# Projecting a raw memory and applying its norm at eviction, with the token norm inside the keys' stage

**Profiler page.** The page is one execution under the profiler, slowest core; times in us unless marked ns, Lnnn a source line. Parts: engine busy times, 40 slices in busy tenths (PEclk is TensorE's granted clock), DMA queues, the critical chain, the costliest instruction groups (busy, mean ns, idle before and its releaser), DMA issues.

```text
span 3233.4 us, 54045 instructions
## 1 busy us (share of the span) xinstructions
PE 3016.3 (93%) x21026; PEld 2785.2 (86%) x21026; DVE 2006.9 (62%) x2971; ACT 1363.3 (42%) x1825; POOL 256.2 (8%) x294
## 2 busy tenths in 40 slices
PE   5999998999666999999899999999999999999999
PEld 4799998867565898999799999999999888777887
DVE  4445886754132333653579996777774677777776
ACT  3343332354232333333334444777774444444444
POOL 1000001001000000100001111101100011111110
PEclk8999999989888999999899999999999999999999
DMA  4467878335445697977578778888888799999995
GB/s 161 162 229 273 281 270 190 119 117 196 166 166 188 264 379 259 345 272 259 183 261 293 271 279 297 302 320 318 319 321 286 279 344 339 328 325 336 336 354 189
DMA packets 227188, 854.95 MB, mean 264 GB/s; under 512 B 24768, under 2 KB 47312, under 8 KB 205104
## 3 DMA queue, kind: packets, MB, share of 16 engines
q1 hardware_dynamic: 182336, 563.68, 49.8%
q0 software_dynamic: 27088, 246.09, 21.3%
q10 hardware_dynamic: 17568, 42.48, 3.5%
HBM read 800.44 MB, written 139.26 MB: 291 GB/s over the span
## 4 chain that ended last, share of the span: by engine, by line
PE 76%; DMA 9%; DVE 8%; ACT 4%; issue 2%; DVEq 1%; SPq 0%; ACTq 0%; POOL 0%
PE ps L1547 18%; PE ps L1548 18%; PE ps L1549 18%; DMA raw<-in_v_rows 5%; PE ps L2029 4%; PE ps L2030 4%; PE ps L2031 4%; DVE w_lo L930 3%; PE ps L1994 2%; ACT w_hi L628 2%; DMA raw<-in_w_gate_oproj 2%; DMA raw<-in_w_proj 1%; PE ps L1647 1%; PE ps L1719 1%; PE ps L1582 1%
## 5 line engine op out<-in xcount | busy, mean ns | idle before, releaser
L930 DVE TENSOR_TENSOR w_lo<-raw,w_hi 128x1024 fp32r<-128x1024 f32 x864 | 1056.9, 1224 | 1020.2 <-ACT w_hi L628 1013.0
L628 ACT ACTIVATE w_hi<-raw 128x1024 fp32r<-128x1024 f32 x864 | 912.6, 1059 | 1518.6 <-PE ps L1549 900.0
L1547 PE MATMUL ps<-xs_hi,w_hi 128*128 128x320 f32 (+1 forms) x4672 | 1410.8, 302 | 47.8 <-ACT hb L670 11.8
L1548 PE MATMUL ps<-xs_lo,w_hi 128*128 128x320 f32 (+1 forms) x4672 | 1394.4, 298 | 0.0
L1549 PE MATMUL ps<-xs_hi,w_lo 128*128 128x320 f32 (+1 forms) x4672 | 1393.8, 298 | 0.0
L1547 PEld LDWEIGHTS ps<-xs_hi,w_hi 128*128 128x128 f32 x4672 | 893.7, 191 | 66.8 <-issue 43.7
L1548 PEld LDWEIGHTS ps<-xs_lo,w_hi 128*128 128x128 f32 x4672 | 894.1, 191 | 1.1
L1549 PEld LDWEIGHTS ps<-xs_hi,w_lo 128*128 128x128 f32 x4672 | 893.2, 191 | 0.0
L2029 PE MATMUL ps<-w_hi,cf_hi 128*128 128x512 f32 x1024 | 401.8, 392 | 10.8 <-DVE cf_lo L1500 10.6
L2031 PE MATMUL ps<-w_hi,cf_lo 128*128 128x512 f32 x1024 | 402.7, 393 | 0.0
L2030 PE MATMUL ps<-w_lo,cf_hi 128*128 128x512 f32 x1024 | 402.4, 393 | 0.0
(11 more groups left out here) (295 smaller groups left out, 1901.7 us busy)
## 6 DMA issues: line engine op xcount, KB each, us to landing
raw<-in_w_u SPq DMA_DIRECT2D x256, 512.0 KB, 4.7
raw<-in_v_rows SPq DMA_DIRECT2D x256, 512.0 KB, 6.4
raw<-in_w_gate_oproj SPq DMA_DIRECT2D x136, 512.0 KB, 5.6
raw<-in_w_proj SPq DMA_DIRECT2D x120, 512.0 KB, 4.6
o_sw_k<-in_sw_k POOLq DMA_DIRECT2D x32, 1020.0 KB, 7.2
o_sw_v<-in_sw_v POOLq DMA_DIRECT2D x32, 1020.0 KB, 7.1
kv<-in_k_units SPq DMA_DIRECT2D x104, 256.0 KB, 6.5
kv<-in_v_units SPq DMA_DIRECT2D x104, 256.0 KB, 7.1
```

What stands on the lines that cost most here:

```text
L628: A(w_hi[:, s, :], raw[:, s, :], ACT.Copy).then_inc(hi_done, 1)
L930: TT(w_lo[:, s, :], raw[:, s, :], w_hi[:, s, :].bitcast(F32), ALU.subtract).then_inc(lo_done, 1)
L1547: pe.matmul(out, a_hi, b_hi, start=start, stop=False)
L1548: pe.matmul(out, a_hi, b_lo, start=False, stop=False)
```

**Starting point.**

| | us |
|---|---|
| median of 3 runs | 3236.42 (3231.67 to 3237.03) |
| the profiled execution | 3235.01 |
| its span in the profile | 3233.4 |
| TensorE matmul busy | 3016.3 (93%) |
| VectorE busy | 2006.9 (62%) |
| ScalarE busy | 1363.3 (42%) |
| mean granted TensorE clock | 0.965 of full speed |

**Reference program.**

```python
def rmsnorm(x, g):
    y = x * lax.rsqrt(jnp.mean(x * x, axis=-1, keepdims=True) + EPS)
    return y * g

def memory_kv(mem, mem_norm_g, w_k, w_v, k_g):      # mem: 256 x 2048
    mn = rmsnorm(mem, mem_norm_g)
    k = rmsnorm((mn @ w_k).reshape(B, N_MEM, MEM_H, MEM_HD), k_g)     # w_k: 2048 x 1024
    v = (mn @ w_v).reshape(B, N_MEM, MEM_H, MEM_HD)                   # w_v: 2048 x 1024
    return k, v

def layer(x, ...):
    xn = rmsnorm(x, norm1_g)
    hcat = xn @ w_in
    ...
```

**Change tried.** The memory is loaded in four parts, with the first weight blocks between them. ScalarE and VectorE split memory times gain, without the norm's factor, into buffers of their own (`mx_hi`, `mx_lo`). The sums of the memory's squares run between the first key tiles, and each key tile is multiplied by the reciprocal root when it leaves PSUM. For the values, whose rows are the memory tokens, the factor is turned by two TensorE transposes and applied per partition. The squares, the root and the scaling of the tokens move into the keys' stage, and the tokens' split into the values' stage, as `xs_hi` and `xs_lo` no longer hold the memory. Key tiles rotate over four banks of PSUM instead of two. The parameters are loaded by a queue of ScalarE's, and GpSimd's loads of the convolution's state wait until the values have ended, since `mx_lo` lies where that state goes.

```diff
--- before.py
+++ after.py
@@ -183,8 +183,11 @@
 
         x_raw = sb("x_raw", [P, KT, NT], scope=low)
         m_raw = sb("m_raw", [P, KT, NM], scope=low)
-        sq4 = sb("sq4", [P, 4, NT], scope=low)
+        sq4 = sb("sq4", [P, 2, 4, NT], scope=low)
+        rms_m = sb("rms_m", [P, 2, NM], scope=low)
         rms_x = sb("rms_x", [P, 2, NT], scope=low)
+        rms_col = sb("rms_col", [P, 2], scope=low)
+        mx_hi = sb("mx_hi", [P, KT, NM], F32R, scope=low)
         low.close()
         low = ExitStack()
 
@@ -195,6 +198,9 @@
         mv = sb("mv", [P, 2, MH * MD], scope=high)
         rms_c = sb("rms_c", [P, 2, NT], scope=high)
         PW, SWD = NP + CW - 1, NS + CW - 1
+        ex = ExitStack()
+        mx_lo = sb("mx_lo", [P, KT, NM], F32R, scope=ex)
+        ex.close()
         ex = ExitStack()
         ue = sb("ue", [P, CT, PW + NB * SWD], scope=ex)
         sig = sb("sig", [P, NT], scope=ex)
@@ -297,7 +303,9 @@
         gd_d = scratch("gd_d", [NP // 32, P, PK * 32])
 
 
-        m_loaded, x_loaded, const_loaded = sem("m_loaded"), sem("x_loaded"), sem("const_loaded")
+        m_loaded = [sem(f"m_loaded{i}") for i in range(4)]
+        x_loaded, const_loaded, prm_loaded = sem("x_loaded"), sem("const_loaded"), sem("prm_loaded")
+        m_hi_done, m_lo_done, m_root, r_turned_m = sem("m_hi_done"), sem("m_lo_done"), sem("m_root"), sem("r_turned_m")
         raw_loaded = [sem(f"raw_loaded{i}") for i in range(4)]
         hi_done, lo_done, w_released = sem("hi_done"), sem("lo_done"), sem("w_released")
 
@@ -414,10 +422,15 @@
                 for r in range(4):
                     load(src, r, Place(base + r))
 
-            sp.dma_start(m_raw[:], a["memT"]).then_inc(m_loaded, 16)
+            for c in range(4):
+                sp.dma_start(m_raw[:, 4 * c:4 * c + 4, :], a["memT"][:, 4 * c:4 * c + 4, :]).then_inc(m_loaded[c], 16)
+                if c in (0, 2):
+                    load(a["w_memk"], c // 2, Place(MEMK0 + c // 2))
+            for r in range(2, 4):
+                load(a["w_memk"], r, Place(MEMK0 + r))
             sp.dma_start(x_raw[:], a["xT"]).then_inc(x_loaded, 16)
-            for name, base, blocks in (("w_memk", MEMK0, MEMK_BLOCKS), ("w_memv", MEMV0, MEMV_BLOCKS),
-                                       ("w_proj", PROJ0, PROJ_BLOCKS)):
+            rest_of_stage(a["w_memk"], MEMK0, MEMK_BLOCKS)
+            for name, base, blocks in (("w_memv", MEMV0, MEMV_BLOCKS), ("w_proj", PROJ0, PROJ_BLOCKS)):
                 first_of_stage(a[name], base)
                 rest_of_stage(a[name], base, blocks)
 
@@ -505,9 +518,10 @@
 
         @block.gpsimd
         def _(pool):
-            for dst, name in ((ident, "ident"), (iota, "iota"), (iota16, "iota16"), (slope, "slope"), (prm, "params")):
+            for dst, name in ((ident, "ident"), (iota, "iota"), (iota16, "iota16"), (slope, "slope")):
                 pool.dma_start(dst[:], a[name]).then_inc(const_loaded, 16)
 
+            pool.wait_ge(w_released, MEMV0 + MEMV_BLOCKS)
             for ct in range(CT):
                 pool.dma_start(ue[:, ct, PW:].rearrange("p (b w) -> p b w", b=NB)[:, :, 0:CW - 1],
                                a["conv_state"][:, ct]).then_inc(conv_prev_loaded, 16)
@@ -627,32 +641,55 @@
                     act.wait_ge(w_released, n.value(plus=-3))
                 A(w_hi[:, s, :], raw[:, s, :], ACT.Copy).then_inc(hi_done, 1)
 
-            def width_norm(src, cols, k, sq, root, bank):
-
-                for c in range(4):
-                    if c:
-                        act.wait_ge(sq_summed, 4 * k + c)
-                    A(sq[:, :, 0:cols], src[:, 4 * c:4 * c + 4, :], ACT.Square).then_inc(sq_done, 1)
-                act.wait_ge(sq_summed, 4 * k + 4)
-                A(root[:, 0, 0:cols], ps[:, bank, 0:cols], ACT.Sqrt, bias=EPS, scale=1.0 / D).then_inc(rooted, 1)
-
+            def square(n, src, cols):
+
+                if n >= 2:
+                    act.wait_ge(sq_summed, n - 1)
+                A(sq4[:, n % 2, :, 0:cols], src[:, n % 4 * 4:n % 4 * 4 + 4, :], ACT.Square).then_inc(sq_done, 1)
+
+            def memory_hi(c):
+
+                act.wait_ge(m_loaded[c], 16)
+                for k in range(4 * c, 4 * c + 4):
+                    last = A(mx_hi[:, k, :], m_raw[:, k, :], ACT.Identity, scale=gm[:, k:k + 1])
+                last.then_inc(m_hi_done, 1)
+
+            act.dma_start(prm[:], a["params"]).then_inc(prm_loaded, 16)
+            act.sem_inc(xs_hi_done, 1)
             act.sem_inc(g_spread, 2)
-            act.wait_ge(m_loaded, 16)
-            width_norm(m_raw, NM, 0, sq4, rms_x, 2)
-            act.wait_ge(normed, 1)
-            A(xs_hi[:, :, 0:NM], m_raw[:], ACT.Copy).then_inc(xs_hi_done, 1)
-            for n in range(4):
-                split_hi(Place(n))
-            act.wait_ge(x_loaded, 16)
-            width_norm(x_raw, NT, 1, sq4, rms_x, 3)
-
-            with act.Fori(0, (MEMK_BLOCKS + MEMV_BLOCKS) // 4) as i:
-                for r in range(4):
-                    split_hi(Place(4 + r, (4, i)))
-            act.wait_ge(w_released, PROJ0)
-            act.wait_ge(normed, 2)
-            A(xs_hi[:, 0:8, :], x_raw[:, 0:8, :], ACT.Copy).then_inc(x_hi_half, 1)
-            A(xs_hi[:, 8:16, :], x_raw[:, 8:16, :], ACT.Copy).then_inc(xs_hi_done, 1)
+            act.wait_ge(prm_loaded, 16)
+            memory_hi(0)
+            split_hi(Place(0))
+            memory_hi(1)
+            split_hi(Place(1))
+            memory_hi(2)
+            memory_hi(3)
+            split_hi(Place(2))
+            split_hi(Place(3))
+            for t in range(MEMK_BLOCKS // 2):
+                if t < 2:
+                    square(2 * t, m_raw, NM)
+                    square(2 * t + 1, m_raw, NM)
+                if t == 2:
+                    act.wait_ge(sq_summed, 4)
+                    A(rms_m[:, 0, :], ps[:, 2, 0:NM], ACT.Sqrt, bias=EPS, scale=1.0 / D).then_inc(m_root, 1)
+                split_hi(Place(2 * t + 4))
+                if t in (2, 4):
+                    if t == 2:
+                        act.wait_ge(x_loaded, 16)
+                    square(t + 2, x_raw, NT)
+                    square(t + 3, x_raw, NT)
+                if t == 6:
+                    act.wait_ge(sq_summed, 8)
+                    A(rms_x[:, 0, :], ps[:, 3, 0:NT], ACT.Sqrt, bias=EPS, scale=1.0 / D).then_inc(rooted, 2)
+                split_hi(Place(2 * t + 5))
+            for r in range(MEMV_BLOCKS):
+                split_hi(Place(MEMV0 + 4 + r))
+                if r == 2:
+                    act.wait_ge(normed, 2)
+                    A(xs_hi[:, 0:8, :], x_raw[:, 0:8, :], ACT.Copy).then_inc(x_hi_half, 1)
+                if r == 5:
+                    A(xs_hi[:, 8:16, :], x_raw[:, 8:16, :], ACT.Copy).then_inc(xs_hi_done, 1)
 
             with act.Fori(0, CT // 2) as i:
                 for u in range(2):
@@ -941,42 +978,71 @@
 
             dve.sem_inc(bank_free, 2)
             dve.sem_inc(o_taken, 2)
+            dve.sem_inc(xs_lo_done, 1)
+            dve.sem_inc(normed, 1)
+            dve.memset(ps[:, 4:8, :], 0.0)
             dve.memset(ones[:], 1.0).then_inc(dve_set, 1)
-            dve.memset(ps[:, 4:8, :], 0.0)
+            dve.wait_ge(prm_loaded, 16)
+
+            def memory_lo(c):
+
+                dve.wait_ge(m_hi_done, c + 1)
+                for k in range(4 * c, 4 * c + 4):
+                    last = STT(out=mx_lo[:, k, :], in0=m_raw[:, k, :], scalar=gm[:, k:k + 1],
+                               in1=mx_hi[:, k, :].bitcast(F32), op0=ALU.mult, op1=ALU.subtract)
+                last.then_inc(m_lo_done, 1)
+
+            def keep_key(t):
+
+                ended(Place(MEMK0 + 2 * t + 1))
+                TT(mk[:, t, :], ps[:, (0, 1, 6, 7)[t % 4], 0:NM], rms_m[:, 1, :], ALU.mult).then_inc(bank_free, 1)
+
+            memory_lo(0)
+            split_lo(Place(0))
+            memory_lo(1)
+            split_lo(Place(1))
+            memory_lo(2)
+            memory_lo(3)
+            split_lo(Place(2))
+            split_lo(Place(3))
+            for t in range(MEMK_BLOCKS // 2):
+                split_lo(Place(2 * t + 4))
+                if t == 2:
+                    dve.wait_ge(m_root, 1)
+                    dve.reciprocal(rms_m[:, 1, :], rms_m[:, 0, :]).then_inc(m_root, 1)
+                    dve.drain()
+                    keep_key(0)
+                    keep_key(1)
+                if t == 6:
+                    dve.wait_ge(rooted, 2)
+                    dve.reciprocal(rms_x[:, 1, :], rms_x[:, 0, :])
+                    dve.drain()
+                    scale_by_norm(x_raw, x_raw, g1, rms_x, NT, 0, 6)
+                split_lo(Place(2 * t + 5))
+                if t == 3:
+                    dve.wait_ge(r_turned_m, 1)
+                    dve.tensor_copy(rms_col[:], strided(ps[:, 5, :], 0, [[P, 2]]))
+                if t >= 2:
+                    keep_key(t)
+                if t == 7:
+                    scale_by_norm(x_raw, x_raw, g1, rms_x, NT, 6, 10).then_inc(normed, 1)
```

(96 more changed lines are left out.)

**Estimate beforehand.** TensorE was taken to bound the kernel nearly everywhere except its start. Starting 47 us earlier, less 18 for sums, 3 for clock and 1 for the reciprocal, gave 25; 3 from the tokens' split made 28: 3208 us, range 3199 to 3218.

**Effect.**

| | before | after |
|---|---|---|
| median | 3236.18 us (4 runs, 3231.67 to 3237.03) | 3204.07 us (4 runs, 3198.55 to 3206.93) |
| span of the profiled execution | 3233.4 us | 3199.4 us |
| first key matmul | 58.18 us | 13.42 us |
| first values matmul | 109.17 us | 81.37 us |
| first token matmul | 167.82 us | 140.29 us |

What follows compares the result with a forecast made beforehand.

Steps and rivals of the forecast that it cites:

- TensorE bounds nearly everything, but idles at the start: Whole kernel: TensorE sets the time nearly everywhere, but mostly waits before its first projection matmul, 58.2 us in.
- The keys start at 11 us, 47 earlier: Kernel start: first quarter and parameters at about 5 us, some 6 us more for two quarters' work, then TensorE starts.
- The sums cost 18 us inside the keys' stage: Keys' stage: sums of squares stay TensorE work, four times 1.99 us for memory and four times 2.5 us for tokens.
- The first block loses 3 us at the lower clock: First block of the keys: about 3 us lost, as TensorE's first group before took 3.75 us instead of 1.99.
- The wait for the reciprocal costs 1 us: Keys' stage: TensorE's wait for the reciprocal gives back about 1 us of the earlier start.
- The keys end 25 us earlier: End of the keys' stage: about 25 us earlier, after sums, lower clock and reciprocal are given back.
- The waits for evictions at the end of the keys stay, 4.3 us: Stage ends: eviction waits, 4.3 us behind the keys, stay because the last split and key still precede the values.
- The tokens' split inside the values' stage saves 3 us: Behind the values: about 3 of the 6.6 us wait for the tokens' lower half go, as that split moves earlier.
- Everything behind is shifted by 28 us: All that follows the values' stage: only shifted, so the whole kernel takes 28 us less.
- The strongest way to the other side: Keys' stage: short waits hold the lower clock throughout, adding 46 us, ending at about 3254 us; chance of slower overall 0.03.

**Why the prediction was right.**

The main cause: before, TensorE idled through a serial front, in which ScalarE squared the memory and waited for each sum, VectorE scaled, ScalarE rounded, and only then the tokens were squared and summed in the same way, so that the first key matmul came 58.2 us in. Part of its work there ran at the lower clock (granted 0.50 of full speed from 30 to 46.5 us). The change overlaps these pieces: the first key matmul comes at 13.4 us, the sums fill the keys' stage instead, and the tokens' projection starts 27.5 us earlier (167.8 to 140.3): 21.8 us of TensorE's idle time are gone, and its sums take 16.2 us instead of 23.2. The kernel took 3204.1 us instead of 3236.2 (0.9902, 0.9883 to 0.9920); the forecast was 3208, in a range of 3199 to 3218.

That the memory is projected raw and its norm applied later is one way to the overlap, not the source of the gain. With both norms put back ahead of the keys, but with two buffers of squares and the tokens squared while the memory is scaled, the tokens' projection started at 140.05 us and the kernel took 0.9907 of the time before (0.9890 to 0.9923); its values' stage began 1.8 us later than the changed kernel's, and made that up at a higher granted clock (0.94, there 0.91). And the kernel before with nothing but two buffers and that order started its values 17.6 us earlier, of the 27.8 that the change gave, and took 0.9954 of the time (0.9934 to 0.9975). How these 17.6 us divide between buffers and order, and what makes up the other 10, is not taken apart; loading the memory in four parts instead of one is worth 4.4 us at that point in the changed kernel.

Point by point, what was forecast first:

- TensorE bounds nearly everything, but idles at the start: right. Its waits for ScalarE's squares were 35.4 us in the kernel before, 17.4 of them one wait while the memory was scaled and rounded.
- The keys start at 11 us, 47 earlier: they started at 13.4, 44.8 earlier. The first quarter and the parameters were there at 5.8 us instead of 5, and the load of ScalarE's function table, 1.28 us, began only behind that wait (in the kernel before it ran at 1.1 us, while the memory was loading). The Trainium skill, "ScalarE: Activation LUTs", section "What ACT_TABLE_LOAD costs", gives about 1283 ns for one; the trace agrees with 1.28 us.
- The sums cost 18 us inside the keys' stage: in the chain of waits they take 3.45 us twice and 4.31 us twice, 15.5 us. The estimate came from groups of eight that each followed a wait; two groups in a row took 3.6 us, twice one 4.0.
- The first block loses 3 us at the lower clock: the matmuls began 0.21 us apart until 17.3 us and 0.12 us apart from then on, and the 18 in the first 3.9 us lost about 1.7 us, by an estimate from this spacing. The column of the granted clock reads 1.00 there, so that it was the lower clock is inferred. The Trainium skill, "TensorE: Matmul & The Clock Gate", section "What's actually happening", says that the throttled state is the default and activity releases it; the trace's first matmuls agree.
- The wait for the reciprocal costs 1 us: 1.3 us.
- The keys end 25 us earlier: the first values matmul came 27.8 us earlier (109.2 to 81.4), although the keys started 2.4 us later than forecast, since the sums cost 2.5 us and the clock about 1.3 us less than was put down for them, and a wait of 1.5 us inside the stage went.
- The waits for evictions at the end of the keys stay, 4.3 us: there 2.8 us became 3.5. The 4.3 were misread as all behind the keys; they were two waits, and the other 1.5 us fell inside the stage, where VectorE had been scaling the tokens, and that went.
- The tokens' split inside the values' stage saves 3 us: this step failed. The wait behind the values fell from 6.55 to 4.35 us, but the split's second half, 2.74 us on VectorE, stands ahead of the eviction between the two halves of the values, where TensorE's wait grew from 3.6 to 5.5 us. Together the two waits fell by only 0.3 us, and the stretch from the first values matmul to the first token matmul took 58.92 us instead of 58.65. VectorE, busy for 32.5 us of that stretch, still set the end of a half when its extra work landed right there.
- Everything behind is shifted by 28 us: shifted by 27.5. That the sum came out so near is in part luck, as the late start and the 3 us not saved were offset by the cheaper sums and clock and the wait that went. The other 4.6 us of the medians' 32.1 are not explained; what lies behind the first token matmul varied by 28 us between single executions of eight kernels that are nearly the same there.
- The strongest way to the other side, the lower clock through the whole keys' stage: it did not come, the granted clock of the stage was 1.00.

What the prediction did not see is that nearly the same total could be had with both norms left ahead of the keys, by buffers and order. It took the removed norm for the reason of the early start, while the early start was given back in part as sums inside the stage; sums ahead of a shorter stage came to the same end within 2 us.

**What to carry to other kernels.**

Before an algebraic change moves a norm off the front, look at how the front is paced: an idle wait before every group of sums means that one buffer makes two engines alternate, a long wait between two independent sums that the second was issued too late, and a second buffer and an earlier issue may bring most of the gain (here 17.6 of 27.8 us at the first values matmul). For work that only changes its place on the bounding engine, count the idle time that goes and what the work itself took in either place: here 21.8 us of waits, and 23.2 against 16.2 us for the same sums. Undo the parts of a change together as well as one at a time: here putting back either norm alone cost 7.6 or 8.7 us at the first token matmul, and both together nothing there (1.8 us at the first values matmul). And read the granted clock beside a milestone: the same stage took 55.9 us at 0.95 and 58.7 at 0.91.

**What the runs showed of the hardware that was not expected.**

In all eight traces the chain of waits holds, for 25.3 to 31.7 us, a load of a weight block of 512 KB in the tokens' projection, whose median block landed in 4.6 to 5.2 us. It falls together with the stores of the convolution's state; in the changed kernel, the DMA issues from 439 to 529 us (KB each, median us to landing):

```profile
raw<-in_w_proj SPq DMA_DIRECT2D x22, 512.0 KB, 5.6
...
o_convs<-ue POOLq DMA_DIRECT2D x8, 120.0 KB, 20.9
...
```

TensorE waits 11.5 us there in the changed kernel. That these stores hold the block back is not shown.
